# Delta products with the state as 64x64 tiles in two banks, and other places for the loads of the stick stage

## The diff under test

Four things change. The keys and values that the delta stage loaded tile by tile are loaded by groups of 512 rows in the window stage, whose sync engine waits for them. In the stick stage the rows for each difference are asked for ahead of the past rows of the group before. In the delta stage the state keeps only its 64x64 blocks, and each product with it is one 64x64 tile for each head, with even and odd heads in different banks; the queries' products now come before those that make the new values, in the same two banks. The exponents of the decays are made from one float32 diagonal by 64x64 tiles with a matrix of ones, where two float32r parts (high and low) went through a 128x128 matrix.

```diff
@@ window stage, sync engine
+            for g in range(GROUPS):
+                at, tiles = slice(g * GROUP, (g + 1) * GROUP), slice(g * GT, (g + 1) * GT)
+                sp.dma_start(K["ckT"][:, :, PAD + at.start:PAD + at.stop], S["ckT"][:, :, at].rearrange("a p t -> p a t")
+                             ).then_inc(s["kv_ahead"], 16)
+                sp.dma_start(K["cv_rows"][:, tiles], S["tok"][PAD + at.start:PAD + at.stop, 0:C_W].rearrange("(b k) d -> k b d", k=P)
+                             ).then_inc(s["kv_ahead"], 16)
+            sp.wait_ge(s["kv_ahead"], 32 * GROUPS)
@@ stick stage, sync engine
-            for g in reversed(range(GROUPS)):
+            load_group(GROUPS - 1)
+            sp.dma_start(new_kT[:], S["ckT"][:, :, SEQ:].rearrange("a p t -> p a t")).then_inc(s["new_loaded"], 16)
+            for b2, r0 in ((SAMPLE, PAD + SEQ), (PROMPT, PAST)):
+                sp.dma_start(new_v[:, b2], S["tok"][r0:r0 + DEC_T, 0:W]).then_inc(s["new_loaded"], 16)
+            for g in reversed(range(GROUPS - 1)):
                 load_group(g)
-                if g == GROUPS - 1:
...
-                load_past(g)
+                load_past(g + 1)
+            load_past(0)
@@ delta stage
-        row_high, row_low = sb_r("d_row_logs_high", [P, 2, H]), sb("d_row_logs_low", [P, 2, H])
-        diag_high, diag_low = (sb_r(f"d_log_diag_{n}", [P, H, 2, C]) for n in ("high", "low"))
-        seq_sum_r = sb_r("d_seq_sum", [P, P])
+        diag = sb("d_log_diag", [P, H, 2, C])
...
-        state, faded = sb("d_state", [P, J, P]), sb("d_state_faded", [P, J, P])
+        state, faded = sb("d_state", [P, J, HD]), sb("d_state_faded", [P, J, HD])
...
-        ps_V, ps_Y, ps_O = (ps(f"ps_d_{n}", [P, 512]) for n in ("v", "LX", "out"))
+        ps_VO, ps_Y = ps("ps_d_v_and_out", [P, 2, 512]), ps("ps_d_LX", [P, 512])
...
-        ps_wT = [t[:, 0:J * C].rearrange("p (j t) -> p j t", j=J) for t in (ps_O, ps_late)]
+        ps_wT = [t[:, 0:J * C].rearrange("p (j t) -> p j t", j=J) for t in (ps_late, ps_P)]
...
+        def v_of(h, r):
+            return ps_VO[r, h % 2, h // 2 * HD:(h // 2 + 1) * HD]
+
+        def out_of(h, r):
+            return ps_VO[r, h % 2, (J + h // 2) * HD:(J + h // 2 + 1) * HD]
@@ delta stage, sync engine, in each round
-                sp.wait_ge(s["Y_done"], Y_count[ticks[-2]])
-                load_keys(TILES - k)
-                sp.wait_ge(s["Y_done"], Y_count[ticks[-1]])
-                load_values(TILES - k)
@@ exponents
-                pe.matmul(out, seq_sum_r[:], diag_high[:, halves[half], a], start=True, stop=False)
-                pe.matmul(out, seq_sum_r[:], diag_low[:, halves[half], a], start=False, stop=True)
-                pe.matmul(out, ident_half[:], mask_half[:, int(sample(n))].rearrange("p j (a c) -> p j a c", a=2)[:, :, a],
-                          start=False, stop=True, skip_group_check=True).then_inc(s["G_done"], 1)
+                mask = mask_half[:, int(sample(n))].rearrange("p j (a c) -> p j a c", a=2)[:, :, a]
+                for r in rows_of:
+                    pe.matmul(out[r], K["ones"][r, r], diag[r, halves[half], a], start=True, stop=False)
+                for r in rows_of:
+                    last = pe.matmul(out[r], ident_half[r, r], mask[r], start=False, stop=True)
+                last.then_inc(s["G_done"], 1)
@@ solved
+                pe.wait_ge(s["mats_ready"], min(2 * n + 6, 2 * STEPS))
@@ from_state
+                    pe.wait_ge(s["v_begun"], n + 1)
...
-                for j in range(J):
-                    last = pe.matmul(ps_V[r, j * P:(j + 1) * P], wT[:, j, r], state[:, j, :], start=False, stop=True,
+                for h in range(H if gives(n) else 0):
+                    k = rows_of[h % 2]
+                    pe.matmul(out_of(h, r), chT[k, slot(n), h // 2, r], state[k, h // 2], start=False, stop=False,
+                              skip_group_check=True)
+                for h in range(H):
+                    k = rows_of[h % 2]
+                    last = pe.matmul(v_of(h, r), wT[k, h // 2, r], state[k, h // 2], start=False, stop=(h >= H - 2),
                                      skip_group_check=True)
                 last.then_inc(s["v_done"], 1)
-                for j in range(J if gives(n) else 0):
-                    pe.matmul(ps_O[r, j * P:(j + 1) * P], chT[:, slot(n), j, r], state[:, j, :], start=True, stop=True)
@@ ScalarE
-            def rows_rounded(n):
-                act.wait_ge(s["fac_log_ready"], n + 1)
-                act.activation(row_high[:], fac_log[:, QG:KBE + 1], ACT.Identity).then_inc(s["row_high_ready"], 1)
@@ VectorE
-                dve.wait_ge(s["row_high_ready"], n + 1)
-                dve.tensor_tensor(row_low[:], fac_log[:, QG:KBE + 1], row_high[:].bitcast(F32), ALU.subtract
-                                  ).then_inc(s["rows_split"], 1)
...
-                for hh in range(2):
-                    r = rows_of[hh]
-                    last = dve.tensor_tensor(state[r, :, r], faded[r, :, r],
-                                             ps_U[r, 0:J * HD].rearrange("p (j v) -> p j v", j=J), ALU.add)
-                last.then_inc(s["state_ready"], 1)
+                dve.tensor_tensor(state[:].rearrange("p j v -> p (j v)"), faded[:].rearrange("p j v -> p (j v)"),
+                                  ps_U[:, 0:J * HD], ALU.add).then_inc(s["state_ready"], 1)
```

More of the change, by code:

```diff
@@ L806, in stage_window @@
         ps_O = ps("ps_window_out", [P, 512])
-        s = signals(nc, held, "window", "sink_loaded v_loaded cache_loaded s_sink_loaded blank_ready q_ready sink_placed scores_done "
+        s = signals(nc, held, "window", "kv_ahead sink_loaded v_loaded cache_loaded s_sink_loaded blank_ready q_ready sink_placed scores_done "
                              "bias_ready exps_done p_ready turned turned_copied_dve turned_copied_act out_done mix_copied "
@@ L1169, in load_past @@
                 sp.dma_start(past_v[PROMPT][:, tiles], rows(S["tok"][at, 0:W])).then_inc(sv_loaded[j], 16)
-            for g in reversed(range(GROUPS)):
-                load_group(g)
-                if g == GROUPS - 1:
-                    sp.dma_start(new_kT[:], S["ckT"][:, :, SEQ:].rearrange("a p t -> p a t")).then_inc(s["new_loaded"], 16)
-                    for b2, r0 in ((SAMPLE, PAD + SEQ), (PROMPT, PAST)):
-                        sp.dma_start(new_v[:, b2], S["tok"][r0:r0 + DEC_T, 0:W]).then_inc(s["new_loaded"], 16)
-                load_past(g)
+            load_group(GROUPS - 1)
[3 more added lines that the diff above has]
+            for g in reversed(range(GROUPS - 1)):
+                load_group(g)
+                load_past(g + 1)
+            load_past(0)
             for u in range(OWN_RAW):
@@ L1600, in stage_delta @@
                              "squares_ready soft_in_ready soft_ready g_ready norms_done logs_ready sums_done fac_log_ready "
-                             "fac_ready sums_ready row_high_ready rows_split diag_ready kv_done kv_ready G_done wgt_ready qk_done mats_ready L_ready X_1_ready "
-                             "X_T_begun Z_done0 Z_done1 X_ready0 X_ready1 Y_done Y_ready wT_done wT_ready v_done v_ready faded_ready "
+                             "fac_ready sums_ready diag_ready kv_done kv_ready G_done wgt_ready qk_done mats_ready L_ready X_1_ready "
+                             "X_T_begun Z_done0 Z_done1 X_ready0 X_ready1 Y_done Y_ready wT_done wT_ready v_begun v_done v_ready faded_ready "
                              "state_done state_ready out_done out_added sq_ready out_ss_ready "
                              "out_r_ready out_ready outT_done mix_ready chT_blank s_state_loaded s_qT_ready s_k_decay_ready "
-                             "s_state_done s_state_ready kT_blank")
-        kv_ahead = signal(nc, held, "delta", "kv_ahead")
+                             "s_state_done s_state_ready")
         s["state_stored"] = stores["state_stored"]
@@ L1632, in stage_delta, with new_of @@
         rows = lambda t: t.rearrange("p h c -> p (h c)")
+        def v_of(h, r):
+            return ps_VO[r, h % 2, h // 2 * HD:(h // 2 + 1) * HD]
+        def out_of(h, r):
+            return ps_VO[r, h % 2, (J + h // 2) * HD:(J + h // 2 + 1) * HD]
+        def new_of(h, r):
+            return v_new[r, at(h) * HD:(at(h) + 1) * HD]
         def kv_in_bank(f):
@@ L1702, in store_states @@
                     dst = OUT["p_b_ssm"].rearrange("(j a) k v -> a k j v", a=2)[hh]
[L1703 to L1710, removed]
+                    sp.dma_start(dst, state[r]).then_inc(s["state_stored"], 16)
             load(0)
@@ L1733, in _ @@
                     store_sample_states()
-                if k == 1:
-                    sp.wait_ge(s["kT_blank"], 1)
-                sp.wait_ge(s["Y_done"], Y_count[ticks[-2]])
-                load_keys(TILES - k)
-                sp.wait_ge(s["Y_done"], Y_count[ticks[-1]])
-                load_values(TILES - k)
             store_states()
-            sp.wait_ge(kv_ahead, 16 * 2 * TILES)
```

(45 more changed lines are left out.)

## What the kernel has to compute

```python
def gated_delta(q, k, v, g, beta, s0, chunk):
    ...
    gc = jnp.cumsum(g, axis=-1)
    decay = jnp.exp(jnp.where(causal, gc[..., :, None] - gc[..., None, :], NEG))
    kb = k * beta
    lower = jnp.where(strict, jnp.einsum("...id,...jd->...ij", kb, k) * decay, 0.0)
    rhs = jnp.concatenate([v * beta, kb * jnp.exp(gc)[..., None]], -1)
    sol = lax.linalg.triangular_solve(lower + jnp.eye(chunk, dtype=F32), rhs,
                                      left_side=True, lower=True, unit_diagonal=True)
    u, w = sol[..., :dv], sol[..., dv:]
    intra = jnp.where(causal, jnp.einsum("...id,...jd->...ij", q, k) * decay, 0.0)

    def step(s, inp):
        q_i, k_i, u_i, w_i, gc_i, a_i = inp
        v_new = u_i - jnp.einsum("bhck,bhkv->bhcv", w_i, s)
        o = (jnp.einsum("bhck,bhkv->bhcv", q_i * jnp.exp(gc_i)[..., None], s)
             + jnp.einsum("bhcs,bhsv->bhcv", a_i, v_new))
        g_last = gc_i[..., -1:]
        s = (s * jnp.exp(g_last)[..., None]
             + jnp.einsum("bhck,bhcv->bhkv", k_i * jnp.exp(g_last - gc_i)[..., None], v_new))
        return s, o
    ...

def sb_attend(q, k, v, qpos):
    z = jnp.einsum("bqhd,bkhd->bhqk", q, k).astype(F32) * HEAD_DIM ** -0.5
    mask = jnp.arange(k.shape[1])[None, :] < qpos[:, None]
    log_keep = jnp.where(mask, -jax.nn.softplus(z), 0.0)
    after = lax.cumsum(log_keep, axis=3, reverse=True) - log_keep
    a = jnp.where(mask, jnp.exp(jax.nn.log_sigmoid(z) + after), 0.0)
    return jnp.einsum("bhqk,bkhd->bqhd", a.astype(v.dtype), v)
```

## Baseline

| what | us |
|---|---|
| time, median of 3 runs (lowest, highest) | 1138.05 (1137.53, 1140.5) |
| the profiled execution's own time | 1141.27 |
| its span on the slowest core (the fastest core) | 1139.5 (1119.8) |
| 0 to 394 us: TensorE busy, granted clock | 353.07, 0.97 |
| 394 to 440 us: TensorE busy, granted clock | 25.37, 0.74 |
| 440 to 755 us: TensorE busy, granted clock | 277.87, 0.96 |
| 755 to 860 us: TensorE busy, granted clock | 84.18, 0.89 |
| 860 to 1139.5 us: TensorE busy, granted clock | 258.09, 0.97 |
| 440 to 755 us: VectorE, ScalarE, GpSimd busy | 188.03, 148.62, 180.67 |
| one instruction of the state update (VectorE, 64x192) | 0.350 |

### Its profile

How to read it: one execution, slowest core, us unless ns; L and a number is a source line. 1 busy time by engine, 2 the same in 40 slices (tenths; PEclk the granted TensorE clock), 3 DMA queues, 4 the chain that set the end, 5 groups by cost and what they waited for, 6 DMA issues and landing times. The chain is left out here.

```text
span 1139.5 us, 34769 instructions; the slowest of 8 cores (1119.8 to 1139.5 us)
## 1 busy us (share of the span) xinstructions
PE 998.6 (88%) x14746; PEld 873.1 (77%) x14746; DVE 665.1 (58%) x1403; ACT 502.4 (44%) x1139; POOL 282.8 (25%) x543
## 2 busy tenths in 40 slices
PE   3699999998999774789899999976799899999995
PEld 2577878778999743688888888864468699999994
DVE  2577584773733453566666666545675567776433
ACT  0436264472314241345454554523465655555332
POOL 0010120110010065656565566502200320000000
PEclk9889999998999985999999999987899999999998
DMA  8776866645244203012111120005703245555532
GB/s 270 238 230 213 269 214 233 202 133 168 93 154 152 72 6 77 3 32 50 38 40 46 40 59 23 17 17 161 232 2 118 86 133 169 178 168 167 167 95 42
DMA packets 72633, 136.99 MB, mean 120 GB/s; under 512 B 12288, under 2 KB 41792, under 8 KB 72480
## 3 DMA queue, kind: packets, MB, share of 16 engines
q1 hardware_dynamic: 69152, 123.83, 35.7%
q10 hardware_dynamic: 2336, 8.46, 2.5%
q0 software_dynamic: 992, 2.50, 0.6%
HBM read 120.92 MB, written 13.95 MB: 118 GB/s over the span
## 5 line engine op out<-in xcount | busy, mean ns | idle before, releaser
L428 PE MATMUL ps_feature<-hT_high,w_in_high 128*128 128x512 f32 (+2 forms) x440 | 153.0, 348 | 5.1 <-DVE hT_low L640 4.2
L429 PE MATMUL ps_feature<-hT_low,w_in_high 128*128 128x512 f32 (+2 forms) x440 | 150.5, 342 | 0.0
L430 PE MATMUL ps_feature<-hT_high,w_in_low 128*128 128x512 f32 (+2 forms) x440 | 149.8, 341 | 0.0
L2751 DVE TENSOR_TENSOR own_w_low<-const_ring,own_w_high 128x1024 fp32r<-128x1024 f32 x74 | 90.9, 1230 | 68.6 <-ACT own_w_high L2673 68.6
L2593 PE MATMUL ps_own<-own_in_high,own_w_high 128*128 128x290 f32 (+1 forms) x416 | 125.7, 302 | 4.1 <-DVE own_in_low L2807 3.3
L2594 PE MATMUL ps_own<-own_in_low,own_w_high 128*128 128x290 f32 (+1 forms) x416 | 122.9, 296 | 0.0
L2595 PE MATMUL ps_own<-own_in_high,own_w_low 128*128 128x290 f32 (+1 forms) x416 | 122.5, 295 | 0.0
L2673 ACT ACTIVATE own_w_high<-const_ring 128x1024 fp32r<-128x1024 f32 x74 | 78.3, 1059 | 87.3 <-PE ps_own L2595 49.7
L428 PEld LDWEIGHTS ps_feature<-hT_high,w_in_high 128*128 128x128 f32 x440 | 84.8, 193 | 15.6 <-issue 6.1
L509 ACT ACTIVATE w_in_high<-w_in_ring 128x1024 fp32r<-128x1024 f32 (+2 forms) x57 | 56.3, 997 | 89.0 <-PE ps_token L448 46.6
L430 PEld LDWEIGHTS ps_feature<-hT_high,w_in_low 128*128 128x128 f32 x440 | 84.7, 192 | 8.9
(11 more groups left out here) (394 smaller groups left out, 2456.7 us busy)
## 6 DMA issues: line engine op xcount, KB each, us to landing
const_ring<-in_w_ada SPq DMA_DIRECT2D x48, 512.0 KB, 6.5
w_in_ring<-in_w_in SPq DMA_DIRECT2D x45, 512.0 KB, 5.2
const_ring<-in_w_gate SPq DMA_DIRECT2D x22, 512.0 KB, 3.7
const_ring<-in_w_up SPq DMA_DIRECT2D x22, 512.0 KB, 3.7
const_ring<-in_w_down SPq DMA_DIRECT2D x22, 512.0 KB, 3.6
x_tile<-in_x_prompt ACTq DMA_DIRECT2D x16, 512.0 KB, 4.6
scratch_convT<-conv_sum SPq DMA_DIRECT2D x18, 256.0 KB, 2.3
d_convT<-scratch_convT SPq DMA_DIRECT2D x33, 128.0 KB, 2.4
```

Source lines behind the costliest of these rows:

```text
L428: pe.matmul(out, high[:, cols], h_high, start=(k == 0), stop=False)
L429: pe.matmul(out, high[:, cols], h_low, start=False, stop=False)
L430: last = pe.matmul(out, low[:, cols], h_high, start=False, stop=(k == DC - 1))
L2751: dve.tensor_tensor(w_low[:, u % SPLIT], w[:, u % RAW], w_high[:, u % SPLIT].bitcast(F32), ALU.subtract).then_inc(s["low_ready"], 1)
```

## Timing with the edit

New time over old: 0.9942, so faster.

The changed kernel took 1132.81 us against 1140.72 us of the kernel before, timed beside each other: ratio 0.9942, 95% interval 0.9914 to 0.997. Timed once more as the base of an experiment it took 1132.66 us against 1140.22 us: 0.9926 (0.9896 to 0.9955). So it is faster by 7 to 8 us by these medians, about half of the 15 us that were forecast. The medians are over all runs; the ratios leave out those in which the cores of a die showed a lower granted clock and took longer, and by them the gain is 0.58 and 0.74%, 6.6 and 8.4 us.

A forecast was written before the change was run, and what follows sets the result against it. TensorE was taken to set the pace in the delta stage; delta 11 us plus stick 5 us minus window 1 us gave 15 us, so 1123 us, 8 times in 10 between 1108 and 1134.

The forecast's parts named there:

- The delta stage: From about 430 to 780 us: TensorE sets the pace, and shorter products and waits give about 11 us net.
- TensorE's products with the state: Delta stage: 0.80 us to 0.42 us per chunk, 12 us over 32 chunks, plus about 2 us from the queries' products.
- the exponents as unchanged: Delta stage: the exponents keep about their 0.5 us, with fewer rows but full float32 columns.
- a third of the gain would be lost: Delta stage: a third of the shorter products' gain becomes waits for copies between inverse levels, leaving about 11 us net.
- TensorE sets the pace: Delta stage: TensorE was busy 278 of the 315 us from 440 to 755, so its work bounds the stage.
- scattered trifles: Delta stage: what TensorE waits for is scattered in pieces of about a microsecond or less.
- The lighter VectorE, ScalarE and GpSimd: Delta stage: one of two 0.35 us state updates per chunk and splitting work go, shortening TensorE's waits by about 2 us.
- The window stage: From 394 to about 428 us: 4.2 MB of loads need 18 us at 232 GB/s, nothing added; 1 us allowed.
- The stick stage: About 780 to 860 us: rows asked for earlier come some 6 us sooner, cutting TensorE's 6.5 us wait; 5 us counted.

## Review

### Why the forecast of 15 us came out as 7 to 8

**The delta stage: right in what was shortened, wrong in what it was worth.** The forecast took 14 us off TensorE's products with the state, counted the exponents as unchanged, took 2 us off its waits, and supposed a third of all that to be lost in waits for the copies between the inverse's levels, so 11 us net. Measured, the stage got 3.9 us shorter. The products gained more than forecast: one chunk's product with the state holds TensorE 0.24 us until the next call where it took 0.80 (forecast 0.42), the exponents 0.22 us where they took 0.50 (forecast no change). All told TensorE's own time in the stage, that is the stage without the stretches of over 0.22 us in which it starts nothing, fell by 25.8 us a core, from 277.4 to 251.6, where 14 us were forecast.

The step that failed is the last one: that a third of the gain would be lost, and to waits for copies. **20.7 of the 25.8 us came back as stops in the middle of calls, where TensorE waited for its own instructions**: 13.4 us of such stops before, 34.1 us after. The waits for other engines, to which the forecast gave the loss, went from 51.8 to 53.3 us only. The instructions come in packets of 16 KB, one for 256 of them, or some 250 records (products and weight loads in the trace). Of the 373 stops on the eight cores 325 end at the same place of a block of 256 instructions, and 87% end 1.2 to 1.65 us after a packet has landed; the next packet starts a median 1.4 us later. So the packets follow each other a median 3.9 us apart, and where TensorE is through with its 256 instructions sooner, it stands. The change made products shorter and more numerous: 19308 records in the stage for 18624, and 120 packets in the page for 117. The products' gain was nearly twice the forecast and the loss, 86% in place of a third, far larger; the two errors pull against each other, so that the net time hides how far off each was.

Three edits of the changed kernel bear this out; each is compared with the same delta code without the edit in the same set of runs. With the exponents alone put back, TensorE had 13.6 us more of its own work in the stage and 204 records less, and the stage was 0.5 us longer: 10.9 us of stops had gone. With the turning (transposing) of keys and values made in half as many instructions, which doubled that call's time, it had 22.8 us more work (at a granted clock of 0.91 to 0.94 where it had been 0.94 to 0.97) and 816 records less, and the stage was 2.9 us longer: 15.8 us of stops had gone. With the exponents' products cut in three, the same columns and 816 records more, stops grew by 8.8 us and the stage by 11.3 us; as the smaller products also took longer (8.2 us more work in the stage), this run shows that instructions bring stops, and not their price. Work that was added while instructions went cost the stage little. The same delta code, run in another set of runs, showed 7 us more of stops and took 6 us longer, and its packets of instructions took a mean 1.12 us each for 1.07.

What can't be settled: the run that was to take work away with the instructions unchanged, with one product of the triangular inverse made on half its columns, took none away (products of 32 columns took 9.3 us where those of 64 took 9.6), so that this side of the argument rests on the three runs above. Nor is it shown what sets the 1.4 us before a packet starts and after it has landed, which with the packet's own 1.0 us make up the 3.9 us.

**"TensorE sets the pace" was half of the truth.** It was busy 278 of 315 us before, but that it was busy did not mean that its work was the limit. The waits of the slowest core for nothing that the profile shows ("issue" in its lists) before add up to 16.6 us in 20 pieces between 432 and 790 us; the forecast took them for scattered trifles. After the change they add up to 32.4 us in 46 pieces.

**The lighter VectorE, ScalarE and GpSimd** (one state update of 0.35 us for two, and no splitting) were counted with 2 us. TensorE's waits for other engines did not shrink (51.8 to 53.3 us), so nothing of it is to be seen in the time.

**The window stage: right.** The 4.2 MB of keys and values were asked for by about 412 us and the stage lasted 34.1 us as before; the forecast allowed 1 us.

**The stick stage: right in its cause, a little too large.** Forecast 5 us, measured 3.7 us (80.2 to 76.5 us, mean of the cores). TensorE's 6.5 us of waiting for the value differences, from which the 5 us came, were those of the slowest core; the mean of the eight cores was 3.2 us before and 0.3 us after, so the term was read too large. With the old order of loads alone put back the stage took 80.5 us again and TensorE waited 7.5 us on the slowest core, 5.2 us in the mean.

### What to carry to other kernels

Where an engine does many short instructions, ask what brings them: lay the instruction queue's packets beside the stops that the profile calls "issue", count the instructions between the ends of the stops, and if these are whole blocks of 256 and end a fixed time after the packets, count instructions, not columns. Here a change that made each product cheaper but needed more of them gave most of its gain back. The other way round, with 204 records less 13.6 us more work cost the stage only 0.5 us, but no edit that made the records fewer made the stage shorter. A load moved forward into a stage whose DMA moved little (6 GB/s from 399 to 427 us before) cost nothing here, and asking first for what the longest chain needs gave nearly all of its wait back.

### What the runs showed that was not expected

- A float32 product of 64x64 tiles took TensorE nearly as long with 32 columns as with 64: 9.3 and 9.6 us for 240 records at the same granted clock, 1.00. The Trainium skill ("TensorEngine Tiling (Array Packing)", section "Instruction Overhead") says that a product with one column takes as long as one with 60; the run is in line with it for 32 against 64.
- Twelve products in 64x128 tiles took 1.49 us, 24 in 64x64 tiles with the same columns 0.74 us. The same page of the Trainium skill (section "Available Configurations") lists two tiles of 64x128 and four of 64x64, and the trace agrees: the products start two at a time, 6 to 7 ns apart, and four at a time. But a pair takes 112 ns and a four only 58 ns; why a pair takes twice as long was not tried.
- TensorE stood at the ends of its 256-instruction blocks already before the change (12.1 us in the delta stage), and the shorter its products were made, the longer it stood (31.2 us after).
- Two sets of runs on one chip differed by 6 us in the same delta code, and by 7 us in its stops; the kernel before was 1146.21 us in the one and 1140.22 us in the other.
